# RMSNorm statistics by quarters of the tokens on four column groups, with root and inverse on 136 columns

**Profile.** One profiled execution on the slowest core, in us unless ns is written; L12 is line 12 of the kernel. 1 busy time (PEld: TensorE's weight loads), 2 busy tenths in 40 slices (PEclk: granted clock), 3 DMA queues, 4 the chain that ended last, 5 costly groups with the idle time before them and its releaser, 6 DMA issues.

```text
span 3235.4 us, 55110 instructions
## 1 busy us (share of the span) xinstructions
PE 2998.2 (93%) x22232; PEld 2793.8 (86%) x22232; DVE 1468.3 (45%) x2111; ACT 1148.0 (35%) x1631; POOL 252.6 (8%) x388
## 2 busy tenths in 40 slices
PE   6999998999998988989999899999898688899996
PEld 5799997988886857989999689999897478899996
DVE  4544424787877233254432534442433053544423
ACT  3433322555554333243332313332212243433322
POOL 0000000122323010000000000000000201000000
PEclk9999999999998998999999999999999899999998
DMA  6432322233332333322322142322331703222321
GB/s 208 132 89 85 90 87 69 73 98 100 93 107 73 112 138 105 90 59 87 88 87 89 52 145 84 91 86 87 113 91 47 269 14 87 68 84 85 90 87 51
DMA packets 444958, 306.48 MB, mean 95 GB/s; under 512 B 12516, under 2 KB 415644, under 8 KB 444700
## 3 DMA queue, kind: packets, MB, share of 16 engines
q1 hardware_dynamic: 421780, 231.03, 24.7%
q0 software_dynamic: 19744, 69.48, 6.4%
q10 hardware_dynamic: 3328, 4.47, 0.4%
HBM read 282.73 MB, written 22.20 MB: 94 GB/s over the span
## 4 chain that ended last, share of the span: by engine, by line
PE 80%; DVE 10%; issue 3%; ACT 3%; DMA 2%; POOL 0%; ACTq 0%; SPq 0%; DVEq 0%; POOLq 0%
PE PS L988 61%; PE PS L1057 5%; PE PS L1238 4%; PE PS L1034 2%; DVE yT L1553 1%; PE PS L1130 1%; DVE rb L1538 1%; PE PS L1152 1%; DMA kvr<-in_cache_mem_kv 1%; PE PS L1420 1%; PE PS L1430 1%; DMA kvn<-kvs 1%; DVE wlo L1534 1%; DVE Lh L1877 1%; PE PS L1198 1%
## 5 line engine op out<-in xcount | busy, mean ns | idle before, releaser
L1534 DVE TENSOR_TENSOR wlo<-raw,whi 128x1024 fp32r<-128x1024 f32 (+2 forms) x401 | 488.7, 1219 | 762.5 <-ACT whi L559 752.5
L988 PE MATMUL PS<-hH,whi 128*128 128x272 f32 x3280 | 682.1, 289 | 15.3 <-DVE hL L1549 7.6
L988 PE MATMUL PS<-hH,wlo 128*128 128x272 f32 x3280 | 680.8, 289 | 0.0
L988 PE MATMUL PS<-hL,whi 128*128 128x272 f32 x3280 | 678.2, 288 | 0.0
L559 ACT ACTIVATE whi<-raw 128x1024 fp32r<-128x1024 f32 (+2 forms) x401 | 412.8, 1029 | 627.7 <-PE PS L988 553.3
L988 PEld LDWEIGHTS PS<-hH,whi 128*128 128x128 f32 x3280 | 518.3, 189 | 18.5 <-issue 17.2
L988 PEld LDWEIGHTS PS<-hL,whi 128*128 128x128 f32 x3280 | 517.7, 189 | 0.0
L988 PEld LDWEIGHTS PS<-hH,wlo 128*128 128x128 f32 x3280 | 514.0, 190 | 0.0
L988 PE MATMUL PS<-H,whi 128*128 128x272 f32 x1984 | 412.2, 289 | 4.8 <-DVE L L1982 2.5
L988 PE MATMUL PS<-H,wlo 128*128 128x272 f32 x1984 | 412.1, 289 | 0.0
L988 PE MATMUL PS<-L,whi 128*128 128x272 f32 x1984 | 410.5, 288 | 0.0
(11 more groups left out here) (369 smaller groups left out, 3366.4 us busy)
## 6 DMA issues: line engine op xcount, KB each, us to landing
raw<-in_w_ffn_gu SPq DMA_DIRECT2D x176, 512.0 KB, 3.9
kvr<-in_cache_mem_kv POOLq DMA_DIRECT2D x32, 1024.0 KB, 8.4
raw<-in_w_in_a SPq DMA_DIRECT2D x57, 512.0 KB, 3.9
raw<-in_w_ffn_down SPq DMA_DIRECT2D x64, 448.0 KB, 3.8
rawm<-in_w_mem_kv SPq DMA_DIRECT2D x32, 512.0 KB, 4.4
raw<-in_w_ffn_down SPq DMA_DIRECT2D x32, 512.0 KB, 4.2
raw<-in_w_out_a SPq DMA_DIRECT2D x24, 512.0 KB, 3.8
raw<-in_w_in_b SPq DMA_DIRECT2D x20, 512.0 KB, 3.8
```

What stands on the lines that cost most here:

```text
L988: mm = pe.matmul(PS[:, bank + h, 0:HT], w[:, slot, k * P:(k + 1) * P], x[:, h * HT:(h + 1) * HT], start=first and w is whi and x is hi_k, ...
L1534: dve.tensor_tensor(wlo[:, slot, 0:nk * P], src, whi[:, slot, 0:nk * P].bitcast(F32), ALU.subtract).then_inc(s["w_lo"], 1)
```

**Timings so far.**

| what | value |
|---|---|
| time, median of 3 runs | 3237.45 us (3235.83 to 3239.66) |
| profiled execution: its own time, its span | 3237.15 us, 3235.4 us |
| TensorE busy | 2998.2 us (93%) |
| VectorE busy | 1468.3 us (45%) |
| ScalarE busy | 1148.0 us (35%) |
| chain that ended last, by engine | PE 80%, DVE 10%, issue 3%, ACT 3%, DMA 2% |
| reciprocals `rb` (L1538), 128x544 | 14, of about 3.55 us; 9 of them stand in that chain |
| sums of squares (L1034) in that chain | 1.7% of the span |

**Reference program.**

```python
def rmsnorm(x, g):
    y = x * lax.rsqrt(jnp.mean(x * x, axis=-1, keepdims=True) + EPS)
    return y * g

def swiglu(h, w_gu, w_down):
    gu = h @ w_gu
    return (jax.nn.silu(gu[..., :D_FF]) * gu[..., D_FF:]) @ w_down

x = x + 0.5 * rmsnorm(swiglu(rmsnorm(x, g[0]), w_gu0, w_down0), g[1])
h = rmsnorm(x, g[2])                       # combined input projection, mixer, memory attention
x = x + rmsnorm(concat(mixer, mem_attention) @ w_out, g[3])
x = x + 0.5 * rmsnorm(swiglu(rmsnorm(x, g[4]), w_gu1, w_down1), g[5])
```

**Modification.** The sums of squares are made by four matmuls of 32 columns of ones, one for each quarter of the tokens (136), into four groups of 32 partitions of bank 4. So the root and the reciprocal work on 128x136 values. TensorE then copies the four rows of inverse roots onto all partitions of banks 6 and 7, with a row of ones, in two pairs of matmuls, the second pair of which waits for the first. `residual` and `to_h` read these banks directly. Where the values are needed for longer (`kept_roots`), VectorE copies them to `rb`; in folded norms TensorE makes its four matmuls behind the first output tile of the projection, and each of these projections has its first step taken out of the loop. A semaphore name was saved in the SSD part (`dt_ln` became `dt_e`).

```diff
             def rms(dm, rt=rt):
                 act.wait_ge(s["sq_used"], n.sq + 2)
-                act.activation(rt[:, :].rearrange("p (h t) -> p h t", h=2), PS[:, 4:6, 0:HT], ACT.Sqrt,
-                               bias=epsc, scale=1.0 / dm).then_inc(s["rt_ready"], 1)
+                act.activation(rt[:, 0:QT], PS[:, 4, 0:QT], ACT.Sqrt, bias=epsc, scale=1.0 / dm).then_inc(s["rt_ready"], 1)
...
+            def roots_out(rt, copied=False):
+                pe.wait_ge(evac[3], n.ev[3] + 1 - copied)
+                pe.wait_ge(s["rb_ready"], n.norm)
+                for j in range(2):
+                    if j:
+                        pe.wait_ge(s["rr_ready"], 2 * n.rows + 1)
+                    for b in range(2):
+                        r = 32 * (2 * b + j)
+                        mm = pe.matmul(PS[:, 6 + b, j * QT:(j + 1) * QT], ones[r:r + 1, :], rt[r:r + 1, QT:2 * QT], start=True, stop=True)
+                    mm.then_inc(s["rr_ready"], 1)
+                n.rows += 1
...
-            def dense(d, hi, lo, pos=lambda j: j, ready=None, summed=False):
+            def dense(d, hi, lo, pos=lambda j: j, ready=None, summed=False, folded=False):
...
+                        if folded and j == 0:
+                            roots_out(rtf, True)
...
             def sums(sq, start, stop):
-                for h in range(2):
-                    mm = pe.matmul(PS[:, 4 + h, 0:HT], ones, sq[:, h * HT:(h + 1) * HT], start=start, stop=stop)
+                for j in range(4):
+                    mm = pe.matmul(PS[32 * j:32 * j + 32, 4, 0:QT], ones[:, 0:32], sq[:, j * QT:(j + 1) * QT], start=start, stop=stop)
                 return mm
...
             def inverse(rt=rt):
                 dve.wait_ge(s["rt_ready"], n.norm + 1)
-                dve.reciprocal(rb[:, :], rt[:, :]).then_inc(s["rb_ready"], 1)
+                dve.reciprocal(rt[:, QT:2 * QT], rt[:, 0:QT]).then_inc(s["rb_ready"], 1)
                 n.norm += 1
-                dve.wait_ge(s["rb_ready"], n.norm)
+            def spread_roots():
+                n.rows += 1
+                dve.wait_ge(s["rr_ready"], 2 * n.rows)
+            def kept_roots():
+                spread_roots()
+                dve.tensor_copy(halves(rb[:, :]), roots).then_inc(evac[3], 1)
+                n.ev[3] += 1
+                dve.wait_ge(evac[3], n.ev[3] + 1)
...
             def scaled(out, src, g):
-                return lambda k: dve.scalar_tensor_tensor(out=out(k), in0=src(k), scalar=g(k), in1=rb[:, :], op0=ALU.mult, op1=ALU.mult)
+                return lambda k: dve.scalar_tensor_tensor(out=halves(out(k)), in0=halves(src(k)), scalar=g(k), in1=roots, op0=ALU.mult, op1=ALU.mult)
```

More of the change, by code:

```diff
@@ L31 @@
 HT = T // 2
+QT = T // 4
 HP = SEQ - HT
@@ L146 @@
  t_ready hi_ready lo_ready pn_t x_done blk_evac blk_out stage_free w_in0 w_in1 f_tr f_ev y_out
- warmed m_in0 m_in1 m_in2 m_in3 conv_in hist_tr dt_e dt_u dt_ln dt_v scan_done dtt_tr alb_sub de_done
+ warmed m_in0 m_in1 m_in2 m_in3 conv_in hist_tr dt_e dt_u dt_v rr_ready scan_done dtt_tr alb_sub de_done
  col_g hist_g tap0 taps conv_done cvn_done tok_ready cb_ready cvt_ready small_read btok_ready
@@ L234, in build_trunk @@
         PS = ctx.enter_context(nc.psum_tensor("PS", [P, 8, 512], F32))
+        roots = PS[:, 6:8, 0:HT]
+        halves = lambda ap: ap.rearrange("p (h t) -> p h t", h=2)
         kvs = nc.dram_tensor("kvs", (T, GD * 512), F32).ap()
@@ L284, in __init__ @@
                 self.mid = self.blk = self.out = 0
-                self.sq = self.norm = self.t = self.res = self.unscaled = self.warm = 0
+                self.sq = self.norm = self.t = self.res = self.unscaled = self.warm = self.rows = 0
         class Arena:
@@ L780, in _ @@
                     act.wait_ge(s["dt_u"], 1)
-                    act.activation(dts[:, 4, :], dts[:, 3, :], ACT.Ln).then_inc(s["dt_ln"], 1)
+                    act.activation(dts[:, 4, :], dts[:, 3, :], ACT.Ln).then_inc(s["dt_e"], 1)
                     act.wait_ge(s["pz"], 2)
@@ L999, in products, with body @@
                 return mm
-            def dense(d, hi, lo, pos=lambda j: j, ready=None, summed=False):
+            def roots_out(rt, copied=False):
[10 more added lines that the diff above has]
+            def dense(d, hi, lo, pos=lambda j: j, ready=None, summed=False, folded=False):
+                n.ev[3] += folded
                 e = list(n.ev)
-                def body(i):
+                def body(i, folded=False):
                     seen = [0] * 4
@@ L1017, in body @@
                                      None if j else ready).then_inc(s["w_mm"], 1)
-                step_loop(pe, d.n, body)
+                        if folded and j == 0:
+                            roots_out(rtf, True)
+                if folded:
+                    body(0, True)
+                step_loop(pe, d.n, body, int(folded))
                 if summed:
@@ L1027, in dense @@
                     n.sq += KD
+                    roots_out(rt)
                 for j in range(d.tiles):
@@ L1131, in scores @@
                     mm.then_inc(s["sc_ready"], 1)
+                if l == 0:
+                    n.ev[3] += 1
+                    roots_out(rt, True)
                 pe.wait_ge(s["kt_ev"], 2 * l + 2)
                 scores(0)
+                pe.wait_ge(evac[3], n.ev[3] + 1)
                 scores(1)
@@ L1211, in ffn @@
                     folded_stats()
-                dense(ph["gu", l, f], hH_of, hL_of, ready=h_ready)
+                dense(ph["gu", l, f], hH_of, hL_of, ready=h_ready, folded=(l, f) != (1, 0))
                 dense(ph["down", l, f], lambda k: H24[:, k, :], lambda k: L24[:, k, :], ready=lambda k: (s["mid_lo"], n.mid + k + 3), summed=True)
@@ L1402, in _ @@
                     folded_stats()
-                    dense(ph["in_b"], hH_of, hL_of, ready=h_ready)
+                    dense(ph["in_b"], hH_of, hL_of, ready=h_ready, folded=True)
                     dense(ph["qm", 1], hH_of, hL_of)
@@ L1682, in ffn, with gu @@
                 e0 = list(n.ev)
-                def gu(i):
+                def gu(i, folded=False):
                     for b in range(2):
@@ L1687, in gu @@
                         split(u + 1, (d.u0 + 1) % 2)
-                        halves = lambda ap: ap.rearrange("p (h t) -> p h t", h=2)
+                        if folded and b == 0:
+                            kept_roots()
                         dve.wait_ge(s["w_mm"], u + 3)
@@ L1702, in gu @@
                         dve.tensor_tensor(L24[:, bass.ds(2 * i + b, 1), :], prod[:, b:b + 1, :], H24[:, bass.ds(2 * i + b, 1), :].bitcast(F32), ALU.subtract).then_inc(s["mid_lo"], 1)
+                gu(0, (l, f) != (1, 0))
                 if f == 0:
-                    gu(0)
                     dve.wait_ge(s["stage_free"], 2 * 4 + GD * l + 1)
-                step_loop(dve, d.n, gu, int(f == 0))
+                step_loop(dve, d.n, gu, 1)
                 for j in range(4):
@@ L1791, in _ @@
                     st(dve.tensor_tensor(dts[:, 1, :], dts[:, 1, :], dts[:, 5, :], ALU.mult))
-                    dve.wait_ge(s["dt_ln"], 1)
+                    dve.wait_ge(s["dt_e"], 4)
                     st.wait()
@@ L1954, in _, with queries, body @@
                     d = ph["qm", 0]
-                    def queries(d, early=0, dst=None, first=0, scale=MD ** -0.5, pos=(0, 1)):
-                        def body(i, early=0):
+                    def queries(d, early=0, dst=None, first=0, scale=MD ** -0.5, pos=(0, 1), folded=False):
+                        def body(i, early=0, folded=False):
                             for j in range(early, 2):
                                 split(d.u0 + i * 2 + j + 1, (d.u0 + j + 1) % 2)
+                                if folded and j == 0:
+                                    kept_roots()
                             for j in range(2 if dst else 0):
@@ L1966, in queries @@
                             body(0, early)
-                        step_loop(dve, d.n, body, int(early > 0))
+                        if folded:
+                            body(0, folded=True)
+                        step_loop(dve, d.n, body, int(early > 0 or folded))
                         for j in pos:
@@ L1990, in _ @@
                     inverse(rtf)
-                    queries(ph["in_b"], dst=M1, first=12, scale=HD ** -0.5)
+                    queries(ph["in_b"], dst=M1, first=12, scale=HD ** -0.5, folded=True)
                     queries(ph["qm", 1], dst=yT)
```

**Estimate beforehand.** TensorE was taken to bound the kernel almost everywhere, standing still at nine norms for a 5.5 us serial chain. Gains of 28 less 1, 2 and 5 us gave 20 us, so 3217 us; range 3207 to 3229 us.

**Outcome.** Run time went down by 0.5%.

| | kernel before | changed kernel | ratio (95% interval) |
|---|---|---|---|
| first comparison, medians of 4 runs each | 3238.55 us | 3218.39 us | 0.995 (0.9934 to 0.9966) |
| second comparison, side by side later (11 and 7 runs) | 3232.97 us | 3219.28 us | 0.9965 (0.9952 to 0.9978) |

The median of the changed kernel repeats within 1 us; that of the kernel before moved by 5.6 us. So the gain is 13.7 to 20.2 us by the medians, and both intervals hold a gain of about 11 to 15 us. The profiled execution took 3216.91 us, with a span of 3215.2 us.

A forecast was written before the change was run, and what follows sets the result against it.

The forecast's parts named there:

- reciprocal, root and sums: At nine norms: reciprocal 3.56 to 0.95 us, root 0.72 to about 0.35 us, last sum 1.20 to about 0.5 us.
- Net 2.6 us at each of nine norms: Serial chain at nine norms: shorter reciprocal, root and sums less about 1.0 us of spreading, some 23 us in all.
- the spread of the roots: At nine norms: two pairs of one-row matmuls, one behind the other, with two hand-overs, add about 1.0 us.
- the clock at the folded starts: At four places the SwiGLU may start at clock 0.50 after shorter sums, losing 2 us each; 5 us counted.
- The spread in the folded projections: Four folded projections get one-row matmuls in TensorE's stream, about 1 us each; the shorter last sum gives 0.7 back.
- the SSD norm: Sums no longer pace the squares there; at ScalarE's pace, about 0.7 us each, 4 us more go away.
- reads of PSUM cost VectorE 2 us: VectorE reads the roots from PSUM, which costs perhaps 2 us in all.
- the fall of 20 us: Whole kernel: 28 - 1 - 2 - 5 = 20 us less, so 3217 us.
- The way to the other side: Spreading 3 us per norm, PSUM reads 0.1 us per scaling, folded starts losing 3 us each: about 3243 us; slower 0.04.

**Why the forecast time was met, and which of its steps missed.**

**The main cause.** The kernel is faster because a serial chain in which TensorE stands still became shorter at nine norms, and the reciprocal is most of it. With the reciprocal alone on 136 instead of 544 columns, and nothing else of the change, the kernel took 3208.2 us against 3233.2 us: 25.0 us, of which nine reciprocals that fell from 3.56 to 1.01 us make 23.0 us. With the sums alone in four column groups it took 3225.7 us, 7.5 us less. Added up, both would be 32.5 us; the whole change gave 20.2 us in one comparison (3238.6 to 3218.4 us) and 13.7 us in the other (3233.0 to 3219.3 us). The 7.5 us of the sums are already net of the lower clock that they bring. So the 12.3 to 18.8 us that are missing went mainly into spreading the roots: by the trace about 17 us at the nine norms and 4 us in the folded projections, of which the shorter root gives back 3 us. No run took the spread out alone.

**Right: reciprocal, root and sums.** They were put at 0.95, 0.35 and 0.5 us, and took 1.01, 0.38 and 0.48 us. The columns set the time of the reciprocal: 3.55 us for 544 and 1.00 us for 136. The eight matmul instructions of 136 columns in four groups took 0.48 us where the four of 272 columns took 1.20 us, 2.5 times as fast, both at a granted clock of 1.00. The Trainium skill, "TensorE: Matmul & The Clock Gate", Part 3, says that products in different column groups run at the same time; the trace agrees, with this 2.5.

**Wrong: "Net 2.6 us at each of nine norms".** In the norm after the first SwiGLU it was 5.56 - 3.81 = 1.75 us, and over the nine it was 1.0 to 2.4 us, 16 us in all; least where VectorE first copies the roots to `rb`, which takes 0.74 us more. The term that was mis-sized is the spread of the roots: put at 1.0 us, it takes 1.88 us. It is two pairs of one-row matmuls, the second of which waits for the first, and TensorE has been idle before. In seven of the nine norms the clock stood at 0.50 and the pairs took 0.83 to 0.85 us each. In one norm it fell to 0.50 on the way: there the first pair took 0.52 us and the second 0.81 us. In one it stayed at 1.00: 0.52 and 0.53 us. At nine norms this alone is 8 us less gain than the sum had.

**Right in its mechanism, too small: the clock at the folded starts.** It was counted with 5 us. In the residual ahead of the second SwiGLU TensorE was busy for 1.19 and 1.31 us in two stretches of 4 us and for 2.01 us in the third, the clock stayed at 0.50 (1.2 GHz), and the first output tiles of the four folded projections took 31.65 us in all instead of 24.06 us: 7.6 us lost. With the old sums made beside the new ones, only to keep TensorE at work, the first tiles took 6.21 or 6.22 us and the kernel 3212.3 us instead of 3219.3 us. With the sums alone in groups the clock was at 0.50 in the same place, and the same products of the four folded starts took 6.1 us more than before, so that neither the spreading nor the copies of the roots are needed for it. The Trainium skill, "TensorE: Matmul & The Clock Gate", section "HAM oscillation — how this bites in real kernels", describes a clock that falls to half while TensorE waits between short bursts of products, so that the next burst starts slow. The trace agrees in what followed: bursts of 0.68 us with waits of 1.34 us between them ran at 0.50 throughout, and the projection behind them started at 0.50; here the clock had fallen already in the norm before the bursts, while ahead of the first SwiGLU it fell between them, from 1.00 at 134 to 138 us over 0.65 to 0.50 at 142 us.

**The spread in the folded projections** was put at 1 us each against 0.7 us from the last sum: it took 1.0 us, and the last sum went from 1.18 to 0.68 us, and not to 0.48 us, since it too runs at 0.50.

**Too small: the SSD norm.** About 4 us were forecast; from the first square to the end of the root it went from 17.11 to 11.42 us, 5.7 us, as the squares follow each other at 0.60 us and not at 0.7. Of this 1.55 us go back: the 16 transposes behind it ran at a clock of 1.00 before (1.98 us) and take 3.53 us now, at 0.57 in their stretch of 4 us.

**Wrong: reads of PSUM cost VectorE 2 us.** The scalings take 780 ns with the roots in PSUM and 778 ns with them in SBUF: nothing.

**The sum.** About 16 us at nine norms, 5.7 - 1.5 us at the SSD norm, less 7.6 us of clock and 4 us of spreading, plus 2 us of shorter last sums at the folded starts: some 11 us by the traces. That is the lower end of both comparisons. The time was met, 3218.4 us where 3217 us was forecast, but the fall of 20 us was not earned term by term: in the first comparison the kernel before stood higher than in the second, and that the forecast was met so closely is in part luck. Part of what the pair of profiles shows beyond the 11 us lies in stretches that the change does not touch. From the work of VectorE on the step sizes of SSD (3.46 us long) to the first square of the SSD norm it was 529.4 us before and 526.0 us after; but it was 525.8 us with the reciprocal alone shortened and 528.3 us in another profile of the changed kernel. In the dilated attention six products took 3.78 us before and 1.99 us after, at a granted clock of 0.50 and 0.99. Why the clock stands at one level or the other there was not tried.

**A sum of the prediction that does not come out.** The way to the other side was put at about 3243 us. Its own terms, 18 us more for the spread, 7 us for 72 scalings in place of 2 us, and 12 us at the folded starts in place of 5 us, turn the 20 us of gain into 10 us of loss, about 3247 us. The outcome is far from either.

**What to carry to other kernels.**

Where an engine stands idle for a chain of small steps, time each step over its columns: what computes the same values on every partition can be laid out over the partitions instead, at the price of one spread, and that spread has to be priced with its hand-overs at the low clock. Making TensorE's work smaller inside a stretch that another engine paces gains little there (0.5 us of each last sum here) and can leave the next dense stretch to start at half clock; products that nobody needs were worth 7.0 us here. When two medians of one kernel differ by more than the effect that is looked for, set the variants side by side in one comparison.

**What the runs showed of the hardware that had not been expected.**

- Extra work made the kernel faster: 28 rounds of sums with products that nothing reads beside them, and 3212.3 us instead of 3219.3 us.
- The time of the spreading matmuls of one row and 136 columns goes with the clock: a pair took 0.46 to 0.53 us at a granted clock of 1.00 and 0.81 to 0.85 us where it was at 0.50 or had just fallen.
- A factor read from PSUM by VectorE costs no more than one from SBUF in this operation: 780 against 778 ns.
